# Log decays of the SSD heads: copied from DRAM to all partitions instead of multiplied out on TensorE

## What was changed

The log decays of a layer are stored once to a DRAM scratch, one row of 512 values (2 KB) for each head. For each head, SyncE then issues a load that copies this row to all 128 partitions, straight into `E[h % 4]`, where ScalarE works in place. The loads stand in SyncE's order right behind the weight loads of set halves. `decay`, `sel`, `H` and the rounding of `H` in two parts are gone, and the transposed log decays are formed once and not twice. ScalarE's `exp` of a head stands one half later; the sums of squares write to `zs` in place of `E[0]`.

```diff
+def decay_loads():
+    after = {}
+    for layer in range(DEPTH):
+        for q in range(NG):
+            body = 8 * layer * CHUNKS + 8 * (PH_SSD + 2 * (q + 1))
+            for h, at in enumerate((-1, 0, 5, 6, 11, 12, 13, 14)):
+                after[body + at] = (layer, q, h)
+    return after
...
+            def decay_row(L, q, h):
+                G = L * NG + q
+                if q == 0 and h == 0:
+                    sp.wait_ge(s_("H_stored"), (L + 1) * DMA)
+                if h >= 4:
+                    sp.wait_ge(s_("y_part"), G * HG + h - 3)
+                elif h >= 2:
+                    sp.wait_ge(s_("stT_done"), G + 1)
+                elif G:
+                    sp.wait_ge(s_("y_part"), (G - 1) * HG + 5 + h)
+                row = h_dram[L, q * HG + h:q * HG + h + 1, :].to_broadcast([P, 4 * P])
+                sp.dma_start(E[h % 4].rearrange("p d s n -> p (d s n)"), row).then_inc(e_loaded[h % 4], DMA)
...
             def half(L, c, i, w, block):
                 load(w[L, block, i])
...
+                if k in DECAY_LOADS:
+                    decay_row(*DECAY_LOADS[k])
...
                     for ds in range(4):
-                        for w in range(2):
-                            mm = fp32(A[NH * w:NH * w + NH, 0, ds * P:(ds + 1) * P], SA[:, 8 + ds, :], (Umat, Lmat)[ds // 2], ds == 0)
+                        mm = fp32(A[0:NH, 0, ds * P:(ds + 1) * P], SA[:, 8 + ds, :], (Umat, Lmat)[ds // 2], ds == 0)
...
-                def decay(q, h):
-
-                    if h == 0:
-                        pe.wait_ge(s_("H_ready"), L + 1)
-                        pe.wait_ge(s_("ST_ready"), L * NG + q + 1)
-                    if h >= 2:
-                        pe.wait_ge(s_("exp_done"), (L * NG + q) * HG + h - 1)
-                    b = A[:, 2 + h % 2, :]
-                    mm = pe.matmul(b, sel[:, q * HG + h:q * HG + h + 1].to_broadcast([P, P]), H[:].rearrange("p d s n -> p (d s n)"),
-                                   start=True, stop=True, skip_group_check=True)
-                    mm.then_inc(s_("decay_done"), 1)
...
                     for h in range(HG):
-                        st[h] = [lambda h=h: decay(q, h)] + st.get(h, [])
                         st[4 + h] = st.get(4 + h, []) + [lambda h=h: y_diag(q, h)]
...
-                def H_hi():
+                def H_copy():
                     act.wait_ge(s_("acsT_done"), L + 1)
-                    act.activation(H[:].rearrange("p d s n -> p (d s n)"), A[:, 0, :], F.Copy).then_inc(s_("H_hi"), 1)
+                    act.activation(Hs[:], A[0:NH, 0, :], F.Copy).then_inc(s_("H_copied"), 1)
+                    act.wait_ge(s_("H_copied"), L + 1)
+                    act.dma_start(h_dram[L], Hs[:]).then_inc(s_("H_stored"), DMA)
...
                 def exp(q, h):
                     G = L * NG + q
-                    act.wait_ge(s_("decay_done"), G * HG + h + 1)
-                    if h >= 4:
-                        act.wait_ge(s_("y_part"), G * HG + h - 3)
+                    act.wait_ge(e_loaded[h % 4], (G * 2 + h // 4 + 1) * DMA)
                     e = E[h % 4]
                     for d in range(2):
                         for s in range(2):
-                            ins = act.activation(e[:, d, s, :], A[:, 2 + h % 2, (2 * d + s) * P:(2 * d + s + 1) * P],
-                                                 F.Relu, scale=-1.0, bias=SA[:, 2 * d + s, q * HG + h:q * HG + h + 1])
+                            ins = act.activation(e[:, d, s, :], e[:, d, s, :], F.Relu, scale=-1.0,
+                                                 bias=SA[:, 2 * d + s, q * HG + h:q * HG + h + 1])
...
                     for h in range(HG):
-                        st[2 + h] = [lambda h=h: exp(q, h)] + st.get(2 + h, [])
+                        st[3 + h] = [lambda h=h: exp(q, h)] + st.get(3 + h, [])
```

More of the change, by code:

```diff
@@ L152 @@
 LOAD_OF_HALF, LOAD_OF_TILE = raw_order()
+def decay_loads():
[6 more added lines that the diff above has]
+    return after
+DECAY_LOADS = decay_loads()
 HOLDS = dict([(n, ("half", i)) for i, n in enumerate(LOAD_OF_HALF)] + [(n, ("tile", i)) for i, n in LOAD_OF_TILE.items()])
@@ L235, in build @@
         x_dram = nc.dram_tensor("x_scratch", (2, TOK, D_MODEL), F32).ap()
+        h_dram = nc.dram_tensor("log_decay_scratch", (DEPTH, NH, 4 * P), F32).ap()
         gate_dram = nc.dram_tensor("gate_scratch", (2, D_MODEL), F32).ap()
@@ L308, in build @@
         fng = part(2048, 5376)
-        sel32 = part(NH, 4864)
         modg = part(512, 0).rearrange("p (t n) -> p t n", t=2)
@@ L315, in build @@
         one = cst[0:P, K_U + P - 1:K_U + P]
-        sel = sb("sel", [P, NH], F32R)
         cond = sb("cond", [P, KT, 32])
@@ L323, in build @@
         SA = sb("SA", [P, NQ, NH])
-        H = sb("H", [P, 2, 2, P], F32R)
+        Hs = sb("Hs", [NH, 4 * P])
         half_exp = sb("half_exp", [P, 2])
@@ L335, in build @@
         raw_loaded = [sem(f"raw_loaded{i}") for i in range(SLOTS)]
+        e_loaded = [sem(f"e_loaded{i}") for i in range(4)]
         z_loaded = [sem(f"z_loaded{i}") for i in range(Z_SLOTS)]
@@ L736, in log_decays @@
                     pe.wait_ge(s_("chw_ready"), L + 1)
-                    pe.wait_ge(s_("const_cast"), 1)
                     fp32(A[:, 3, 0:256].rearrange("p (d s n) -> p d s n", d=2, s=2)[:, 0], Umat, SA[:, 8:10, :], True)
@@ L753, in cb @@
                         pe.wait_ge(s_("conv_silu"), L * 12 + 3)
-                        pe.wait_ge(s_("H_ready"), L + 1)
+                        pe.wait_ge(s_("H_copied"), L + 1)
                         pe.wait_ge(s_("tail_ready"), L + 1)
@@ L828, in final_states @@
                 def final_states(q):
-                    pe.wait_ge(s_("exp_done"), (L * NG + q) * HG + HG)
                     pe.wait_ge(s_("xw_ready"), L * NG + q + 1)
@@ L1092, in layer @@
                       33: [lambda: bc_silu(0), lambda: center(1)], 36: [lambda: bc_silu(1), lambda: center(2)],
-                      38: [H_hi], 39: [lambda: bc_silu(2)]}
+                      38: [H_copy], 39: [lambda: bc_silu(2)]}
                 if L == 0:
@@ L1101, in layer @@
                     xT_copy(3)
-                    act.wait_ge(s_("masks_loaded"), DMA)
-                    act.activation(sel[:], sel32, F.Copy).then_inc(s_("const_cast"), 1)
                     h_hi(0)
@@ L1175, in squares @@
                             ch.wait()
-                        ch.link(act.activation(E[0].rearrange("p d s n -> p (d s n)"), y[:, s], F.Square, accum_out=ss[:, s:s + 1]))
+                        ch.link(act.activation(zs[:, s], y[:, s], F.Square, accum_out=ss[:, s:s + 1]))
                     ch.wait()
@@ L1525, in cumulative @@
                         .then_inc(s_("tail_ready"), 1)
[L1527 to L1530, removed]
                 def decay_dt():
@@ L1537, in layer @@
                       34: [lambda: conv_bc(1, 0)], 35: [lambda: conv_bc(1, 1)], 37: [lambda: conv_bc(2, 0)],
-                      38: [lambda: conv_bc(2, 1)], 39: [H_lo, cumulative]}
+                      38: [lambda: conv_bc(2, 1)], 39: [cumulative]}
                 if L == 0:
@@ L1864, in _ @@
                 pool.dma_start(x2[:, s], v).then_inc(s_("x_loaded"), DMA)
-            pool.dma_start(sel32, a["cst"][:, K_SEL:K_WIDTH]).then_inc(s_("masks_loaded"), DMA)
             wait_alone(pool, s_("half_exp_set"), 1)
```

## What the kernel has to compute

```python
acs = jnp.cumsum(dtc * a.reshape(g, r), axis=2)          # log decays, one row of 128 per head
seg = acs_t[..., :, None] - acs_t[..., None, :]
decay_in = jnp.exp(jnp.where(lower, seg, -jnp.inf))
y_diag = jnp.einsum('bcgij,bcgrij,bcjgrp->bcigrp', cb, decay_in, xdt)
```

## The kernel as it stood

| | before |
|---|---|
| Median of three runs | 2906.3 us |
| Profiled execution, its own time | 2906.22 us |
| Its span | 2904.3 us |
| TensorE matmul busy | 2830.5 us (97%) |
| VectorE busy | 1771.6 us (61%) |
| ScalarE busy | 1497.6 us (52%) |
| Matmuls of `decay` (L785) | 128 |
| Window 540 to 590 us: PE, DVE, ACT busy | 50.00, 42.83, 35.28 us |
| The same window: DMA share, GB/s | 0.51, 169 |

### Profiler output for the unedited kernel

One profiled execution on the slowest core, in us unless ns is written; L12 is line 12 of the kernel. 1 busy time (PEld: TensorE's weight loads), 2 busy tenths in 40 slices (PEclk: granted clock), 3 DMA queues, 4 the chain that ended last, 5 costly groups with the idle time before them and its releaser, 6 DMA issues.

```text
span 2904.3 us, 41968 instructions
## 1 busy us (share of the span) xinstructions
PE 2830.5 (97%) x17088; PEld 2403.9 (83%) x17088; DVE 1771.6 (61%) x2255; ACT 1497.6 (52%) x2226; POOL 220.1 (8%) x275
## 2 busy tenths in 40 slices
PE   6999999999999999999989999999999999999998
PEld 3898998988777898877759989989887888897886
DVE  2487888886444455544455878888864444554555
ACT  2356776774333445533334567767743444554443
POOL 1001121120000000000010011211200000000000
PEclk8999999999999999999989999999999999999999
DMA  9844545545777644567886444455457665454665
GB/s 378 332 171 155 165 159 167 185 158 190 279 275 290 208 158 154 172 246 273 285 300 197 169 157 162 160 168 186 155 193 285 196 201 177 155 177 154 202 217 176
DMA packets 166850, 594.28 MB, mean 205 GB/s; under 512 B 20501, under 2 KB 22805, under 8 KB 166273
## 3 DMA queue, kind: packets, MB, share of 16 engines
q1 hardware_dynamic: 155376, 558.24, 55.5%
q0 software_dynamic: 11216, 33.34, 4.0%
q10 hardware_dynamic: 64, 0.02, 0.0%
HBM read 577.85 MB, written 13.66 MB: 204 GB/s over the span
## 4 chain that ended last, share of the span: by engine, by line
PE 87%; DMA 6%; DVE 5%; ACT 1%; issue 1%; SPq 0%; DVEq 0%; POOLq 0%; ACTq 0%
PE PM L411 18%; PE PM L423 17%; PE PM L412 17%; PE PM L416 7%; PE PM L427 7%; PE PM L417 7%; PE A L636 5%; PE A L448 2%; DMA Zt<-in_w_mod 2%; DMA raw<-in_w_out 2%; DVE w_l L389 2%; PE A L633 1%; DVE X L1415 1%; DVE arena L1375 1%; PE A L785 1%; PE PM L633 1%
## 5 line engine op out<-in xcount | busy, mean ns | idle before, releaser
L389 DVE TENSOR_TENSOR w_l<-raw,w_h 128x1024 fp32r<-128x1024 f32 (+1 forms) x880 | 1058.7, 1213 | 989.9 <-ACT w_h L384 981.1
L384 ACT ACTIVATE w_h<-raw 128x1024 fp32r<-128x1024 f32 (+1 forms) x880 | 905.1, 1046 | 842.7 <-PE PM L423 302.4
L411 PE MATMUL PM<-w_h,hT_h 128*128 128x512 f32 x1408 | 565.3, 402 | 2.2 <-issue 2.2
L412 PE MATMUL PM<-w_h,hT_l 128*128 128x512 f32 x1408 | 550.1, 391 | 0.0
L416 PE MATMUL PM<-hT_h,w_h 128*128 128x256 f32 x1920 | 486.6, 291 | 4.8 <-ACT w_h L384 2.5
L417 PE MATMUL PM<-hT_l,w_h 128*128 128x256 f32 x1920 | 470.7, 283 | 0.0
L411 PE MATMUL PM<-w_h,Z 128*128 128x512 f32 x1024 | 407.3, 398 | 9.6 <-ACT w_h L384 6.0
L412 PE MATMUL PM<-w_h,Z 128*128 128x512 f32 x1024 | 401.4, 392 | 0.0
L416 PEld LDWEIGHTS PM<-hT_h,w_h 128*128 128x128 f32 x1920 | 367.5, 191 | 15.8 <-issue 6.8
L423 PE MATMUL PM<-w_l,hT_h 128*128 128x512 f32 x1408 | 377.7, 390 | 0.7 <-DVE w_l L389 0.7
L417 PEld LDWEIGHTS PM<-hT_l,w_h 128*128 128x128 f32 x1920 | 368.1, 192 | 6.6 <-issue 4.8
(11 more groups left out here) (191 smaller groups left out, 2278.1 us busy)
## 6 DMA issues: line engine op xcount, KB each, us to landing
raw<-in_w_in SPq DMA_DIRECT2D x608, 512.0 KB, 3.9
raw<-in_w_ps SPq DMA_DIRECT2D x128, 512.0 KB, 5.2
raw<-in_w_mod SPq DMA_DIRECT2D x112, 512.0 KB, 4.4
Zt<-in_w_mod SPq DMA_DIRECT2D x80, 512.0 KB, 14.1
raw<-in_w_pa SPq DMA_DIRECT2D x64, 512.0 KB, 4.4
raw<-in_w_out SPq DMA_DIRECT2D x64, 512.0 KB, 6.1
arena<-in_state_ssm_fwd POOLq DMA_DIRECT2D x16, 256.0 KB, 3.8
arena<-in_state_ssm_bwd POOLq DMA_DIRECT2D x16, 256.0 KB, 3.8
```

Of the source, the lines that this page charges most:

```text
L384: act.activation(w_h[:, k % RING, :, 0:n], half_raw(k, n), ACT.Copy).then_inc(hi_ready, 1)
L389: dve.tensor_tensor(w_l[:, k % RING, :, 0:n], half_raw(k, n), w_h[:, k % RING, :, 0:n].bitcast(F32), ALU.subtract).then_inc(lo_ready, 1)
L411: pe.matmul(tok_out(s), hi[:, kt, tk], wh, start=kt == 0, stop=False, skip_group_check=True)
L412: pe.matmul(tok_out(s), lo[:, kt, tk], wh, start=False, stop=False, skip_group_check=True)
```

## A guess before measuring

It took TensorE, gapless in the SSD stage with VectorE hardly ahead, as the bound. Per group 5.5 us lost against 1.8 saved gave +3.6, 58 us over 16 groups; between that and 30 it took 44: 2950 us, range 2896 to 2990.

## On the chip

Run time went up by 3.4%.

The changed kernel takes 3006.76 us (median of four runs, 3000.76 to 3008.75) against 2906.1 us before (median of four runs, where the table above has three of them): 1.0341 of the time, 95% interval 1.0324 to 1.0357, or 100.7 us more. The forecast was 2950 us, with 2896 to 2990 us as the range.

A forecast was written before the change was run, and what follows sets the result against it.

The forecast's parts named there:

- a loop through the landing: SSD stage, heads 5 and 7: VectorE's low part, copy landing, exponential, products, next low part; 5.5 us lost per group.
- crediting TensorE's 1.8 us for each group against the loss: SSD stage: 0.23 us of chain removed per head, 29 us over 128 heads, set against 5.5 us lost per group.
- its first point: SSD stage: TensorE has no gap and VectorE is hardly ahead, so delaying VectorE over about a microsecond reaches the end.
- The length of the loop, 8.6 us: Low part 7 to low part 9: landing 3.9, ScalarE 1.8, products 1.7, low part 1.2 us; 8.6 in place of 5.8.
- The choice within the range: Whole kernel: 44 us more as likeliest, between 58 us (landing 3.9 us) and 30 us (landing 3.0 us).

## Afterwards

### Why the forecast was right in direction and wrong in size

**The main cause.** The kernel became 100.7 us slower (2906.1 to 3006.76 us) because the copies of heads 4 to 7 stand behind weight loads that SyncE may issue only when VectorE has finished a low part, the rest `w_l` of a weight half. VectorE needs the head's exponential two low parts later, and a landing (3.6 us) with the exponential (2.0 us) and VectorE's own work doesn't fit between. Two low parts took 9.05 us in place of 5.84 us, twice in a group. Moving these four copies by one weight load settles it: one earlier 2924.03 us, two earlier 2897.48 us, one later 3303.42 us, with the same copies and the same work in all. The Trainium skill, "DMA: Bandwidth & Descriptors" (Rules for kernel authors), advises to issue a DMA early and wait for it late; these runs agree, by 406 us from the latest to the earliest place.

**Slower, by a loop through the landing: right.** The forecast read from the trace before that VectorE was hardly ahead of TensorE (its low part ended at 602.68 us, TensorE took it up at 603.00 us), and named this loop. The chain after runs through it.

**The step that failed: crediting TensorE's 1.8 us for each group against the loss.** The sum took 0.23 us off the end for each of 128 heads because TensorE runs without a gap before, although its first point was that VectorE is barely ahead. VectorE sets the pace as much: before, it has no gap from here to the low part that ends at 602.68 us, 0.3 us before TensorE takes it up (VectorE's timeline before):

```profile
588.53 1.52 DVE L389 TENSOR_TENSOR w_l<-raw,w_h 128x1024 fp32r<-128x1024 f32 x1 [1.77 <-ACT w_h L384]
```

Only the products of heads 0 to 2 stand ahead of TensorE's transposes of x, for which ScalarE and then VectorE wait in each group. Behind them the chain after runs over VectorE to low part 7, the eighth of the group's sixteen, and then through the loop, and the products of heads 3 to 7 taken off TensorE shorten nothing. With all the products put back, unread, the changed kernel took 3009.54 us, 2.8 us more and not 29; in the profiled executions a group took 0.7 and 0.5 us more than in the changed kernel, in the two layers. With the copies two loads earlier and hardly a landing on the chain, the kernel gained only 8.6 us on the kernel before (2906.05 to 2897.48 us), 0.7 us a group. That is the size of three products (3 x 0.23 us), so 0.7 us was to be credited and not 1.8; that it is these three is read from the chain.

**The length of the loop, 8.6 us: near.** It measured 9.05 us. The landing was 3.63 us and not 3.9, but the copy goes out 0.4 us after the low part's end, behind the issue of the weight load, a term that the sum did not have, and the exponential took 2.0 us from landing to end, not 1.8. Twice in a group this is 6.3 us (18.0 us from the end of low part 7 to that of low part 11, 637.33 to 655.36 us, against 11.7 us before, 602.68 to 614.38 us), where the forecast had 5.5 us.

**The choice within the range: too low.** By its own weight-load landing of 3.9 us the forecast's sum gave 58 us more; it was cut to 44 us towards a landing of 3.0 us that no row showed. The copies landed in 3.0 to 7.4 us, 3.6 us in the median. With 3.6 us the same sum makes some 50 us, so the direction of the cut was right and its size was not.

**What the miss adds up to.** Of the 57 us between 44 and 100.7, some 18 are the credit (1.1 us in each of 16 groups), 14 the cut from 58 to 44, 13 the loop (0.8 us a group), and some 11 what is left. Each alone would leave the time within the range (at most 2968 us); together they don't.

**What the sum misses even so.** With 6.3 us lost and 0.7 us given back, sixteen groups make 90 us. The groups cost 5.7 us in the first layer and 6.2 us in the second, near that. The last group of the second layer cost 8.0 us, that of the first 4.9 us, and 3 us came later in the first layer and were not followed. The forecast had sized all sixteen alike. The granted clock was 1.00 in the SSD stage before. After, it fell in places: to 0.88 from 500 to 520 us, 0.83 from 1880 to 1900 us, and 0.77 from 2206 to 2226 us, in the second layer's last group. So part of what is left may be the clock's; that wasn't tried apart.

**Traffic: no cause.** 112 such copies run beside the kernel before, read by nobody, left it at 2904.68 us, 0.9995 of its time (0.9984 to 1.0006). The other 16, of the two last groups, have no counterpart in that run.

### What to carry to other kernels

A transfer that an engine issues in order behind another goes out no earlier than that one may: here the load ahead went out at 637.36 us, right when its slot was free (637.33 us), and the copy at 637.73 us. So its price is read from that one's wait: follow the loop from what frees the slot, over issue, landing and use, back to the same engine, and compare its length with the time the engines leave for it. Where two engines are both close to the pace, work taken off the busier one is credited only for the stretch in which it alone sets the pace. Placing a copy one or two loads earlier can be worth more than the work it replaces: here 82.7 and 109.3 us, against 29 us of products. The copy's own wait is not all: with the copies one load earlier (2924.03 us) a landing of usual length still cost 1.7 us a group, because of what stood on ScalarE between one head's exponential and the next.

### What the hardware showed that was not expected

The copies, each from one DRAM row of 2 KB to 128 partitions, took as long as weight loads of twice their bytes. From 630 to 655 us of the changed kernel five copies landed in 3.6 us in the median and five weight loads in 3.2 us. That a copy goes out right behind a load explains little of it. In the kernel with the copies two loads earlier (2897.48 us), the four of heads 4 to 7 in a group went out 1.6 us or more after the load ahead (589 to 601 us) and landed in 3.3 to 3.7 us. Single copies of the changed kernel took 3.0 to 7.4 us; what made some slow the traces don't tell.

With the copies one load later (3303.42 us), TensorE stood idle for 2.8 to 5.3 us before each of four halves of a group, and its granted clock fell. Windows of that kernel (us: busy us of PE, PEld, DVE, ACT, POOL, granted clock, DMA share, GB/s):

```profile
640.00:660.00 20.00, 20.00 (x155) 18.77 (x154) 14.61 (x19) 14.78 (x25) 3.55 (x4) 1.00 0.51 177
...
680.00:700.00 20.00, 13.02 (x40) 10.16 (x39) 5.89 (x8) 7.69 (x17) 0.00 (x0) 0.70 0.30 108
```

In the window with TensorE busy throughout, the clock is 1.00 (2.4 GHz). In the one with 13.02 of 20 us busy it is 0.70 in the mean, between the two levels of 1.2 and 2.4 GHz, and a product of 512 columns took 0.63 us there in place of 0.39 us. In the group of the changed kernel read above, the gaps before a half are below 1 us, and the window from 590 to 640 us has 46.83 of 50 us busy at a clock of 1.00. So the loop of 9.05 us owes nothing to the clock. Over the whole run the mean clock was 0.986, against 0.990 in the profiled execution before.
